# First up chunks as full products, later head sums, an early odd tile and delayed weight sums

## The diff under test

Four things are changed. The first up chunk of two feed-forward stages is computed as full products, and chunk 1 is the first with seven; the sums of the inputs then have four areas of their own instead of overwriting part of `h`. GpSimd's first weight sums of those stages are those of chunk 1, and wait for the inputs' sums in the one stage and for the norm's squares in the other. The head sums of the gate stage come inside the next chunk, behind its first pair, and ScalarE's inverse root moves with them. In the last output chunk ahead of three norms the odd tile's residual and square are done before the last product is waited for.

```diff
@@ the norm's sum, ahead of norms 2, 5 and 6
-            pe.matmul(bank(5)[:, 0:cols], ones[:, :], h[:, KT - 1, 0:cols], ...
+            pe.matmul(bank(5)[:, 0:cols], ones[:, :], h[:, KT - 2 if k in SEVEN_NORMS else KT - 1, 0:cols], ...
@@ dve_square
-            if 0 < rho < KT - 1:
+            if rho not in (0, last):
@@ pe_ffn1_seven
-            for c in range(UP_CHUNKS):
-                if c == 1:
+            arrived(pe, n0)
+            for half in range(2):
+                k_products(pe, bank(4 + half), lambda k: w[:, n0 % RING, k, half * 128:(half + 1) * 128],
+                           lambda k: h[:, k, :], ready=KT if half == 0 else None)
+            for c in range(1, UP_CHUNKS):
+                if c == 2:
                     pe.wait_ge(S["mods_ready"], 3)
+                    pe.wait_ge(S["bank_free"], r0 + 2)
...
@@ pool_ffn1_seven
-            for c in range(UP_CHUNKS):
+            for c in range(1, UP_CHUNKS):
                 if c == 1:
                     pool.wait_ge(S["ada_turned"], 4)
-                    pool.wait_ge(S["h_ready"], 2 * KT)
+                    pool.wait_ge(second.S2["t_sums"], 4)
@@ dve_ffn1_seven
+                if c == 0:
+                    for m in range(2):
+                        dve.wait_ge(S["products"], 2 * n0 + m + 1)
+                        dve.tensor_copy(wide[:, m, :], bank(4 + m)).then_inc(S["bank_free"], 1)
+                    dve.drain()
@@ pe_z (the block below stood behind chunk c, for c even, and now stands inside chunk c, for c odd)
+                def head_sums():
...
+                    pe.wait_ge(T["l_sq"], 9 + c // 2)
+                    for i in range(4):
+                        ins = pe.matmul(b["bank"](4 + i), b["ones"][:, :], self.o_sq[:, 512 * i:512 * (i + 1)],
+                                        start=True, stop=True)
+                    ins.then_inc(T["l_sum"], 1)
+
+                self.pe_seven(pe, n0 + c, SEVEN1_CHUNKS + c - 1, SEVEN1_ITEMS + c - 1, b["h"], self.z_sums, ready=ready,
+                              behind_first=head_sums if c % 2 else None)
@@ pe_seven
+            if pair == 0 and behind_first is not None:
+                behind_first()
@@ dve_seven_residual
+        def odd_tile():
+            dve.drain()
+            residual(KT - 1, KT - 2)
+
+        if cp == OUT_CHUNKS - 1:
+            self.dve_seven(dve, n, item, out, ahead=odd_tile)
+            residual(KT - 2, KT - 2)
@@ pe_ffn0, dve_ffn0
+        for half in range(2):
+            b["k_products"](pe, b["bank"](half), lambda k: b["w"][:, n0 % RING, k, half * 128:(half + 1) * 128],
+                            lambda k: h[:, k, :], ready=KT * 5 if half == 0 else None)
...
+        for m in range(2):
+            dve.wait_ge(S["products"], 2 * n0 + m + 1)
+            dve.tensor_scalar(self.hidden[:, m, :], b["bank"](m), 0.0, None, ALU.max).then_inc(S["bank_free"], 1)
@@ pool_ffn0
-        for c in range(UP2_CHUNKS + 4 * OUT_CHUNKS):
+        for c in range(1, UP2_CHUNKS + 4 * OUT_CHUNKS):
+            if c == 1:
+                pool.wait_ge(self.b["S"]["n_sq"], 12)
             self.pool_seven(pool, n0 + c)
```

More of the change, by code:

```diff
@@ L78 @@
 IN1_CHUNKS = 9
+SEVEN_NORMS = (2, 5, 6)
 OUT_CHUNKS = D // CHUNK_COLS
@@ L115, in build_program @@
         silu_c = sb("silu_c", 4 * KT)
-        silu_w = sb("silu_w", 2 * KT * SILU_COLS)
+        silu_w = sb("silu_w", 1024)
         rows = sb("rows", 512)
@@ L127, in build_program @@
         h = h_sb[:, :].rearrange("p (k t) -> p k t", k=KT)
-        silu = silu_w[:, :].rearrange("p (b k s) -> p b k s", b=2, k=KT)
+        silu = silu_w[:, 0:2 * KT * SILU_COLS].rearrange("p (b k s) -> p b k s", b=2, k=KT)
         mod = mods[:, :].rearrange("p (l m s) -> p l m s", l=4, s=2)
@@ L206, in build_program @@
             plan(f"gap{2 * li + 1}", ada_count(f"gap{2 * li + 1}"), 0)
-            plan(f"1up{li}", UP_CHUNKS, 2 * UP_CHUNKS if li else 0)
+            plan(f"1up{li}", UP_CHUNKS, 2 * UP_CHUNKS if li else 2)
             plan(f"1down{li}", OUT_CHUNKS * FT_GROUPS, KT if li else 0)
@@ L325, in pe_norm_sums @@
             pe.wait_ge(S["n_sq"], added + 1)
-            pe.matmul(bank(5)[:, 0:cols], ones[:, :], h[:, KT - 1, 0:cols], start=False, stop=True).then_inc(S["n_sum"], 1)
+            pe.matmul(bank(5)[:, 0:cols], ones[:, :], h[:, KT - 2 if k in SEVEN_NORMS else KT - 1, 0:cols], start=False, stop=True).then_inc(S["n_sum"], 1)
             if gap in ADA_PARTS:
@@ L448, in pe_residual, with dve_square @@
                 pe_norm_sums(pe, norm, tok)
-        def dve_square(dve, rho, streams):
+        def dve_square(dve, rho, streams, last=KT - 1):
             part = x[:, rho, 0:streams * SEQ]
@@ L840, in dve_mixers1 @@
             dve.drain().then_inc(S["y_ready"], 1)
-        x_sums = [area(14336 + 1024 * n, 1024, k=4) for n in range(3)]
+        x_sums = [area(at, 1024, k=4) for at in (14336, 15360, 16384, 21504)]
         wide = area(17408, 1024, m=2)
@@ L852, in pe_ffn1_seven @@
             pe.wait_ge(S["bank_free"], r0)
-            for c in range(UP_CHUNKS):
-                if c == 1:
+            arrived(pe, n0)
[4 more added lines that the diff above has]
+                if c == 2:
                     pe.wait_ge(S["mods_ready"], 3)
-                second.pe_seven(pe, n0 + c, c, c, h, x_sums, ready=second.seven_ready(pe, 1, 0) if c == 0 else None)
+                    pe.wait_ge(S["bank_free"], r0 + 2)
+                second.pe_seven(pe, n0 + c, c - 1, c - 1, h, x_sums, ready=second.seven_ready(pe, 1, 0) if c == 1 else None)
             n0 = sched["1down0"][0]
@@ L861, in pe_ffn1_seven @@
                         pe.wait_ge(second.S2["t_sums"], 4 * (g + 2))
-                    second.pe_seven(pe, n0 + FT_GROUPS * cp + g, UP_CHUNKS + FT_GROUPS * cp + g, UP_CHUNKS + cp,
+                    second.pe_seven(pe, n0 + FT_GROUPS * cp + g, UP_CHUNKS - 1 + FT_GROUPS * cp + g, UP_CHUNKS - 1 + cp,
                                     act1[:, at:at + 2 * nk, :], act1_sums[g], g == 0, g == FT_GROUPS - 1, nk=nk)
@@ L882, in act_ffn1_seven @@
                 j, part = divmod(c, 2)
-                second.act_seven(act, c)
-                act.wait_ge(second.S2["products_read"], c + 1)
+                if c == 0:
+                    act.wait_ge(S["bank_free"], sched["1up0"][1] + 2)
+                else:
+                    second.act_seven(act, c - 1)
+                    act.wait_ge(second.S2["products_read"], c)
                 if part == 0:
@@ L894, in act_ffn1_seven @@
             for cp in range(OUT_CHUNKS):
-                second.act_seven(act, UP_CHUNKS + cp)
+                second.act_seven(act, UP_CHUNKS - 1 + cp)
         def dve_ffn1_seven(dve):
@@ L908, in dve_ffn1_seven @@
                 j, part = divmod(c, 2)
-                second.dve_seven(dve, n0 + c, c, lambda m, s: wide[:, m, SEQ * s:SEQ * (s + 1)])
+                if c == 0:
+                    for m in range(2):
+                        dve.wait_ge(S["products"], 2 * n0 + m + 1)
+                        dve.tensor_copy(wide[:, m, :], bank(4 + m)).then_inc(S["bank_free"], 1)
+                    dve.drain()
+                else:
+                    second.dve_seven(dve, n0 + c, c - 1, lambda m, s: wide[:, m, SEQ * s:SEQ * (s + 1)])
                 if c == UP_CHUNKS - 1:
@@ L934, in dve_ffn1_seven @@
             for cp in range(OUT_CHUNKS):
-                second.dve_seven_residual(dve, sched["1down0"][0] + FT_GROUPS * (cp + 1) - 1, UP_CHUNKS + cp, cp, 0)
+                second.dve_seven_residual(dve, sched["1down0"][0] + FT_GROUPS * (cp + 1) - 1, UP_CHUNKS - 1 + cp, cp, 0)
         def pe_ffn1(pe, li):
@@ L1209 @@
 DELTA_STEPS = 16
-SEVEN1_CHUNKS = UP_CHUNKS + OUT_CHUNKS * FT_GROUPS
-SEVEN1_ITEMS = UP_CHUNKS + OUT_CHUNKS
+SEVEN1_CHUNKS = UP_CHUNKS - 1 + OUT_CHUNKS * FT_GROUPS
+SEVEN1_ITEMS = UP_CHUNKS - 1 + OUT_CHUNKS
 SEVEN1_SUMS = 4 * (1 + FT_GROUPS)
@@ L1226, in plan_second @@
     plan("2out0", OUT_CHUNKS * 2, 0)
-    plan("2up0", UP2_CHUNKS, 0)
+    plan("2up0", UP2_CHUNKS, 2)
     plan("2down0", OUT_CHUNKS * 4, 0)
@@ L1650, in ready @@
                         pe.wait_ge(T["t_sums"], SEVEN1_SUMS + {7: 1, 5: 2, 6: 3, 4: 4}[i])
[L1652 to L1662, removed]
+                def head_sums():
+                    if c == 1:
+                        for d in range(2):
+                            pe.wait_ge(T[f"od{d}"], DELTA_STEPS)
+                    else:
+                        pe.wait_ge(T["l_rinv"], 8 + c // 2)
+                    pe.wait_ge(T["l_sq"], 9 + c // 2)
[5 more added lines that the diff above has]
+                              behind_first=head_sums if c % 2 else None)
     def sp_delta(self, sp):
@@ L1749, in act_delta @@
                 self.act_seven(act, item)
+                if half == 1:
+                    b["act_log_exp_set"](act)
+                    act.wait_ge(T["l_sum"], 9 + j)
+                    b["act_rsqrt"](act, self.o_rinv, bank(4, 4), 1.0 / 128).then_inc(T["l_rinv"], 1)
```

(50 more changed lines are left out.)

## The program it belongs to

```python
# first block, layer 0
h = rms_norm(x, g_ffn[li]) * (1.0 + m_lat[4]) + m_lat[3]
x = x + m_lat[5] * conv_ffn(h, ffn_up[li], ffn_conv[li], ffn_conv_b[li], ffn_down[li])
...
# second block, layer 0: the delta-net's readout, then a squared-relu feed-forward
def readout(o, z):
    bsz_, n = z.shape[:2]
    o = rms_norm_2(jnp.swapaxes(o, 1, 2), norm_g)
    o = o * jax.nn.silu(z.reshape(bsz_, n, DN_V_HEADS, DN_HEAD_V).astype(F32))
    return o.reshape(bsz_, n, DN_V_DIM).astype(z.dtype) @ w_out
...
hx = modulate(rms_norm_2(x, norm_ffn_g[i]), mod_x[3], mod_x[4])
x = x + mod_x[5] * squared_relu_ffn(hx, ffn_w1[i], ffn_w2[i])
```

## Where the time went without the edit

| what | before |
|---|---|
| time, median of 3 | 3135.23 us (3134.29 to 3136.88) |
| time of the profiled execution | 3134.55 us |
| span of the profiled execution | 3132.8 us |
| TensorE busy | 2997.5 us, 96% |
| VectorE busy | 1405.6 us, 45% |
| ScalarE busy | 714.0 us, 23% |
| GpSimd busy | 638.4 us, 20% |
| chain that ended last, by engine | TensorE 82%, issue 10%, VectorE 4%, ScalarE 2%, DMA 1% |
| TensorE idle until ScalarE's `h` (L1029), in all | 27.0 us, 18 times |
| TensorE idle until VectorE's added squares (L458) | 12.6 us, 3 times |
| TensorE's head sums (L1661) idle until the squares | 5.1 us, 3 times |

### Its profile

One profiled execution on the slowest core, in us unless ns is written; L12 is line 12 of the kernel. 1 busy time (PEld: TensorE's weight loads), 2 busy tenths in 40 slices (PEclk: granted clock), 3 DMA queues, 4 the chain that ended last, 5 costly groups with the idle time before them and its releaser, 6 DMA issues.

```text
span 3132.8 us, 39359 instructions
## 1 busy us (share of the span) xinstructions
PE 2997.5 (96%) x15593; PEld 2350.8 (75%) x15593; DVE 1405.6 (45%) x2281; ACT 714.0 (23%) x1338; POOL 638.4 (20%) x505
## 2 busy tenths in 40 slices
PE   7999999999999999999899999999899999999999
PEld 3565488888666888544488988878688887698888
DVE  2245478753244332455456666575554222224100
ACT  1233111100322330333244444330100001321100
POOL 1000244543100000000122322244355441020000
PEclk8999999999999999999899999999999999999999
DMA  7446222222436444433100000222122223211443
GB/s 295 175 156 241 92 84 89 87 94 95 135 132 232 160 147 148 188 146 136 62 8 13 16 15 15 86 76 81 67 84 92 82 94 116 77 41 54 145 149 109
DMA packets 51953, 337.67 MB, mean 108 GB/s; under 512 B 6448, under 2 KB 8112, under 8 KB 12752
## 3 DMA queue, kind: packets, MB, share of 16 engines
q1 hardware_dynamic: 47088, 323.05, 28.5%
q10 hardware_dynamic: 3120, 7.14, 0.6%
q0 software_dynamic: 1584, 5.21, 0.5%
HBM read 334.26 MB, written 1.11 MB: 107 GB/s over the span
## 4 chain that ended last, share of the span: by engine, by line
PE 82%; issue 10%; DVE 4%; ACT 2%; DMA 1%; DVEq 1%; ACTq 0%; POOL 0%; SPq 0%; POOLq 0%
PE psum L2674 29%; PE psum L229 21%; PE psum L353 3%; PE psum L1562 3%; PE psum L263 3%; PE psum L658 3%; PE psum L1544 3%; PE psum L2231 2%; PE psum L1553 1%; PE psum L488 1%; ACT h_sb L1029 1%; PE psum L515 1%; DMA ring<-in_stream 1%; PE psum L1600 1%; PE psum L1623 1%
## 5 line engine op out<-in xcount | busy, mean ns | idle before, releaser
L229 PE MATMUL psum<-h_sb,ring 128*128 128x256 f32 (+1 forms) x2336 | 696.5, 459 | 11.0 <-ACT h_sb L1029 9.4
L229 PEld LDWEIGHTS psum<-h_sb,ring 128*128 128x128 f32 x2336 | 444.8, 192 | 251.9 <-issue 204.6
L2674 PE MATMUL psum<-arena,ring 128*128 128x256 f32 x1536 | 350.8, 379 | 0.4 <-DVE arena L2735 0.4
L2674 PEld LDWEIGHTS psum<-arena,ring 128*128 128x128 f32 x1536 | 291.7, 190 | 40.8 <-DVE arena L2735 1.2
L2674 PE MATMUL psum<-arena,c 128*128 128x256 f32 x1104 | 254.9, 379 | 3.1 <-DVE arena L2733 2.9
L2674 PE MATMUL psum<-h_sb,ring 128*128 128x256 f32 x1024 | 242.3, 386 | 8.7 <-ACT h_sb L1029 8.7
L2674 PEld LDWEIGHTS psum<-arena,c 128*128 128x128 f32 x1104 | 209.4, 190 | 33.0 <-DVE arena L2733 3.9
L2674 PEld LDWEIGHTS psum<-h_sb,ring 128*128 128x128 f32 x1024 | 195.6, 193 | 44.3 <-issue 10.2
L229 PE MATMUL psum<-arena,ring 128*128 128x256 f32 x992 | 219.3, 385 | 9.4 <-DVE arena L999 4.7
L1887 POOL TENSOR_TENSOR ring<-c,gates 128x512 f32<-128x512 f32 x32 | 32.6, 1040 | 945.7 <-PE psum L263 729.8
L229 PEld LDWEIGHTS psum<-arena,ring 128*128 128x128 f32 x992 | 191.3, 193 | 37.4 <-DVE arena L999 5.1
(11 more groups left out here) (318 smaller groups left out, 4368.5 us busy)
## 6 DMA issues: line engine op xcount, KB each, us to landing
ring<-in_stream SPq DMA_DIRECT2D x302, 1024.0 KB, 4.8
arena<-decays SPq DMA_DIRECT2D x24, 256.0 KB, 3.6
x_sb<-in_x ACTq DMA_DIRECT2D x1, 2048.0 KB, 19.2
arena<-in_rpb POOLq DMA_DIRECT2D x32, 64.0 KB, 8.3
arena<-in_c POOLq DMA_DIRECT2D x1, 1120.0 KB, 9.3
x_sb<-in_ctx ACTq DMA_DIRECT2D x1, 1024.0 KB, 13.7
c<-in_c ACTq DMA_DIRECT2D x1, 1024.0 KB, 4.9
out<-x_sb POOLq DMA_DIRECT2D x1, 1024.0 KB, 5.0
```

What stands on the lines that cost most here:

```text
L229: ins = pe.matmul(out_ap, lhs(k), rhs(k), start=first and k == 0, stop=last and k == nk - 1)
L2674: ins = pe.matmul(dst, self.seven_weights(n, i, k, nk), self.seven_moving(x, sums, i, k, nk), start=first and j == 0 and k == 0, stop=last ...
```

## On the chip

Run time stayed within half a per cent, down by 0.25%.

The changed kernel took 3126.3 us (median of 8 runs, 3121.2 to 3131.9) against 3135.8 us (8 runs, 3133.6 to 3136.9) before. The ratio is 0.9975 with a 95% interval of 0.9967 to 0.9984: 5 to 10 us faster. The profiled executions have spans of 3124.0 and 3132.8 us.

A forecast was written before the change was run, and what follows sets the result against it. TensorE was taken to bound the kernel nearly everywhere, the change acting where it waits. Gains of 6, 6.5 and 0.7 us less 3.4 gave about 10 us, so 3125.3 us, range 3119.5 to 3130.

The forecast's parts named there:

- First stage: Head of the first up stage: full products gain 5.3 us, GpSimd off the norm perhaps 1.5, late sums cost; 6 us counted.
- GpSimd's weight sums: First up stage, chunk 1: they begin only behind VectorE's sums and may come up to 1 us late.
- Norm 5: Head of the second block's feed-forward: full chunk, GpSimd out of the squares' way and odd tile ahead, 6.5 us gained.
- the full chunk: Second block's feed-forward: first chunk as full products gains about 3 us, by the same sum as the first up stage.
- GpSimd's wait until the squares are done: Ahead of norm 5: residual 0.87 us instead of 2.52, two squarings about 0.9 less each; 3.4 us gained in all.
- The odd tile ahead: Ahead of norm 5: the odd tile done before the last product is waited for gives about 0.6 us.
- meeting the scaled tiles: Behind norm 5: GpSimd now meets the normed tiles instead of the squares, a loss of 0.5 us.
- Norms 2 and 6: At these two norms the change gives 0.7 us together.
- Gate stage: Head sums behind the next pair leave TensorE idle about 1.1 us more per round, 3.4 us lost over three rounds.

## Afterwards

### Why the prediction was right in the whole, and where it missed

The main cause of the 5 to 10 us: TensorE waits less at the heads of two feed-forward stages. The first one, from the modulation's matmuls ahead of norm 1 to the start of chunk 2, took 35.29 us instead of 41.04, so 5.75 us less. The second, from the start of the last product ahead of norm 5 to the start of chunk 2, took 38.73 us instead of 45.16, so 6.43 us less. A loss of 3.46 us in the gate stage took part of it back. The forecast was 3125.3 us, 10 us faster, and 3126.3 us was measured. By the trace the parts come to 8.7 us of the 9.8 that were forecast.

- *First stage, forecast 6 us: 5.75.* A full first chunk doesn't need VectorE's input sums, and half of it runs while the normed tiles arrive. With only the full chunks added to the kernel before, this stretch took 34.67 us instead of 41.04. The forecast feared that GpSimd's weight sums, which now begin only behind VectorE's, come up to 1 us late; with its new wait taken away the stretch was 0.7 us shorter. So in this stage the wait costs, though little.
- *Norm 5, forecast 6.5 us: 6.43, with other parts.* The forecast gave the full chunk 3 us. By itself it brought 1.1 (44.02 us for 45.16): TensorE was granted half its clock for about the first 5 us of the chunk, full-width products then fall behind the tiles, and the chunk took 9.6 us behind the last tile where the forecast had 7.7. GpSimd's wait until the squares are done gave 3.1 us more (40.96), where the forecast had 3.4 less 0.5. The odd tile ahead gave the rest, 2.2 us (38.73), where 0.6 was forecast: the two sums over partitions ran at full clock (1.1 us each) instead of half (2.1 and 1.9 us), and the chunk behind them was at half clock for only about 3.2 us and took 7.9 us behind the last tile. With GpSimd early again in the changed kernel the stretch took 43.42 us, so GpSimd's place was the largest single term. Taken by time instead, the part up to the first scaled tile became 4.75 us shorter (8.67 for 13.42) where 4.0 was counted, and meeting the scaled tiles cost 1.4 us (the last `h` came 10.1 us behind the first scaled tile instead of 8.7) where 0.5 was, so that the whole came out right because the errors cancelled.
- *Norms 2 and 6, forecast 0.7 us together: 1.41 at norm 6, minus 1.44 at norm 2, so nothing.* This is the step that failed. It counted only VectorE's time, and TensorE's granted clock moved as well. At norm 6 the wait ahead of the sums fell from 3.04 to 2.10 us and the clock stayed at full. At norm 2 the wait fell from 3.05 to 2.53 us, but the sums were pulled apart by a 0.74 us gap, and the 64 matmuls behind them took 5.36 us at mostly half clock. With the odd tile's work put back behind the last product they took 3.66 us, and norm 6 became 1.2 us longer. All seven traces agree on norm 2: 5.36 to 5.43 us with the odd tile ahead, 3.66 to 3.94 without. Whether the gap or the shorter wait keeps the clock down there isn't shown.
- *Gate stage, forecast 3.4 us lost: 3.46.* The head sums had filled a wait for the VectorE step that frees the next pair's bank. Moved behind that pair they left 2.85 us of idle time in each of three rounds instead of 1.7. With the head sums put back behind the even chunks the rounds were 29.54 us again instead of 30.70, and the kernel took 3122.6 us. Not forecast: behind such a wait the clock can also be at half. In one trace a pair of the scheme's products took 6.70 us behind it instead of 3.69, and in two rounds of two traces 5.2 us. So the 3.46 us of the profiled execution is the least that this move cost in the three traces that have it.

On what VectorE and GpSimd share: VectorE's residual took 2.52 us beside GpSimd and 0.88 alone, and its squaring 1.60 and 0.69. The Trainium skill, "SBUF — State Buffer", section "Who interferes with whom", says that a VectorE instruction with two SBUF inputs contends with a GpSimd instruction that reads SBUF, and that the lock is exclusive; the traces agree as far as they show it: each of these instructions has two SBUF inputs, and each took longer beside GpSimd's weight sums, which read SBUF.

On the clock: TensorE idled 3.04 us ahead of norm 6's sums and ran them at half clock, and idled 2.10 us and ran them at full. The Trainium skill, "TensorE: Matmul & The Clock Gate", section "HAM oscillation — how this bites in real kernels", describes a matmul kernel in which every wait for a DMA makes the next burst start throttled. The gate stage's 6.70 us pair looks the same, with VectorE in the DMA's place, but here not every wait does it: behind the same 2.85 us the pair took 3.69 us, at full clock, in all three rounds of the changed kernel's trace.

What stays open: with only the full chunks added, the edited stages became 7.7 us shorter by the trace, but the kernel only 2.8 us faster (between 0.3 us slower and 5.6 us faster). One trace cannot settle this, because code that no edit touches also differs between executions: from a ScalarE activation at 1540 us to the start of the gate stage, the seven traces differ by up to 4.6 us. TensorE's granted clock differs there too: from 1560 to 1570 us it was 0.50 in the kernel before and 1.00 in the changed one. Why the clock falls at other places in other executions no run shows.

### What to carry to other kernels

A piece of TensorE work that waits for an operand may be filling a longer wait behind it. Before moving it, find what the work that would run in its place waits for; if it is the same engine's next step, the move only uncovers that wait. And an engine that prepares data early is not free: choose the moment so that it meets the instructions nobody waits for, and read the length of the partner's instructions, not their number. Last, a sum of stretches that equals the difference of two spans proves little until the rest of the program has been compared too.

### What the runs showed of the hardware

TensorE's clock makes short waits cost more than their length, and not in proportion. Idle 2.85 us ahead of a pair cost nothing more in the changed kernel's profile, 3.0 us in one round and 1.5 us in another of a second trace, and 1.5 us in one round of a third: the same code, with rounds of 30.70, 32.2 and 33.70 us. Two short norm sums split by 0.74 to 0.88 us, behind a wait of 2.53 us, came with 1.4 to 1.8 us more in the 64 matmuls behind them, in three traces of three; split by 0.97 us behind a wait of 2.10 us, they ran at full clock in the changed kernel. The run-to-run scatter of these kernels is larger than what was changed, 3118 to 3131 us for one of them. The mean granted clock over the span varied from 0.977 to 0.986 over these runs; by arithmetic 0.001 of it stands for 6 us at half clock in a span of 3130 us, so for at most 3 us of work. Where two kernels differ by one such step, the lengths between equal instructions in the traces say more than ten timed runs do, if more than one trace shows the same length: unchanged code differed by up to 4.6 us between two of them.
